# Set-up of the convolution's taps moved into the first input norm

### What is the reference?

```python
h = layer_norm(x, ln_in_g, ln_in_b)               # x: (16, 2048, 1024) float32
p = h @ w_in                                      # (1024, 9216)
q, k, v, z_sb, c_val, c_gate, z_cv, g_sb, g_cv = split(p)
o = stick_breaking_attention(q, k, v)             # 16 heads of 64, strictly causal
y_sb = (o * silu(z_sb)) @ w_sb_proj
u = causal_depthwise_conv(c_val * sigmoid(c_gate), conv_w, conv_b)   # 31 taps, per channel
u = silu(layer_norm(u, conv_ln_g, conv_ln_b))
y_cv = (u * silu(z_cv)) @ w_cv_proj
merged = sigmoid(g_sb) * y_sb + sigmoid(g_cv) * y_cv
y = layer_norm(2 ** 0.25 * h + merged @ w_out, ln_g, ln_b)
```

### What was edited?

The set-up has no barrier any more, and the engines go on into the first norm. Its scratch lies behind the norm's tiles, from byte 51,200 of the scratch tile on, and the tap matmuls write to two banks of the value product. ScalarE, not VectorE, copies the taps into `wP`, in eight activations in step 4 of the norm's loop, and TensorE waits for them ahead of its first value product. VectorE makes the masks in step 8. The three vectors are no longer spread by matmuls: ScalarE issues twelve DMAs in step 8, each of which fills 32 partitions of `cvec` with 32 elements each, read 128 bytes apart.

```diff
-        cwrow = uview(36864, 1024, F32)
-        cvrow = uview(40960, 1024, F32)
-        cwrep = uview(0, NG * 128, F32)
+        cwrep = uview(51200, NG * 128, F32)
+        cwrow = uview(67584, 1024, F32)
...
         def sp_prog(e):
             e.dma_start(out=cwrow[0:31, :], in_=conv_w).then_inc(s_cwld, 16)
-            for i, v in enumerate((conv_b, cln_g, cln_b)):
-                e.dma_start(out=cvrow[i:i + 1, :], in_=v.rearrange("(o n) -> o n", o=1)).then_inc(s_cvld, 16)
-            barrier(e, 1)
...
         def pe_prog(e):
             e.wait_ge(s_ident, 2)
-            e.wait_ge(s_rep, 2)
+            e.wait_ge(s_rep, 1)
             for g in range(NG):
-                ins = e.matmul(out=lg[0][:, g * 32: g * 32 + 31], lhsT=cwrep[0:31, g * 128:(g + 1) * 128],
+                ins = e.matmul(out=po[g // 16][:, g % 16 * 32: g % 16 * 32 + 31], lhsT=cwrep[0:31, g * 128:(g + 1) * 128],
                                rhs=rev_free(ident32[0:31, 0:31]), start=True, stop=True)
             ins.then_inc(s_cwps, 1)
-            for g in range(NG):
-                ins = e.matmul(out=po[1][:, g * 4: g * 4 + 3], lhsT=cvrep[0:3, g * 128:(g + 1) * 128],
-                               rhs=ident32[0:3, 0:3], start=True, stop=True)
-            ins.then_inc(s_cwps, 1)
-            barrier(e, 1)
...
                         for half in range(2):
+                            if tb == 0 and s == 0:
+                                e.wait_ge(s_wpc, 4)
                             if tb == 0:
                                 e.wait_ge(s_wv[half], 16 * (s + 1))
...
         def act_prog(e):
-            barrier(e, 1)
...
                 for k in range(NB + 6):
+                    if s == 0 and k == 4:
+                        e.wait_ge(s_cwps, 1)
+                        for a in range(NPH):
+                            for h in range(2):
+                                ins = e.activation(out=wP3[32 * a:32 * (a + 1), 16 * h:16 * (h + 1), NPH - 1 - a:NPH - 1 - a + 31],
+                                                   in_=po[h][32 * a:32 * (a + 1), :].rearrange("p (g j) -> p g j", g=16)[:, :, 0:31],
+                                                   func=AF.Copy)
+                            ins.then_inc(s_wpc, 1)
+                    if s == 0 and k == 8:
+                        for i, v in enumerate((conv_b, cln_g, cln_b)):
+                            for a in range(NPH):
+                                e.dma_start(out=cvec[32 * a:32 * (a + 1), i * NG:(i + 1) * NG],
+                                            in_=v.rearrange("(g c) -> c g", g=NG), allow_slow_non_contiguous=True).then_inc(s_cvld, 16)
...
         def dve_prog(e):
...
-            e.wait_ge(s_cvld, 48)
-            e.tensor_copy(out=cvrep[0:3, :].rearrange("p (g a c) -> p g a c", g=NG, a=NPH),
-                          in_=free_ap(cvrow[0:3, :], 0, [[32, NG], [0, NPH], [1, 32]])).then_inc(s_rep, 1)
...
-            e.wait_ge(s_cwps, 1)
-            lg3 = lg[0][:, :].rearrange("p (g j) -> p g j", g=NG)
-            for a in range(NPH):
-                e.tensor_copy(out=wP3[32 * a:32 * (a + 1), :, NPH - 1 - a:NPH - 1 - a + 31],
-                              in_=lg3[32 * a:32 * (a + 1), :, 0:31])
-            e.wait_ge(s_cwps, 2)
-            e.tensor_copy(out=cvec[:, :].rearrange("p (i g) -> p i g", i=3),
-                          in_=po[1][:, 0:128].rearrange("p (g i) -> p g i", g=NG)[:, :, 0:3].rearrange("p g i -> p i g"))
-            barrier(e, 1)
...
+                    if s == 0 and k == 8:
+                        masks()
```

### What did one profiled run look like?

How to read it: one execution, slowest core, us unless ns; L and a number is a source line. 1 busy time by engine, 2 the same in 40 slices (tenths; PEclk the granted TensorE clock), 3 DMA queues, 4 the chain that set the end, 5 groups by cost and what they waited for, 6 DMA issues and landing times.

```text
span 2653.7 us, 40645 instructions; the slowest of 8 cores (2625.2 to 2653.7 us)
## 1 busy us (share of the span) xinstructions
PE 2036.1 (77%) x11720; PEld 949.9 (36%) x11720; DVE 1959.7 (74%) x1344; ACT 1203.3 (45%) x1707; POOL 1858.2 (70%) x1385
## 2 busy tenths in 40 slices
PE   4977777767776997669939777777687769955896
PEld 4433333333333443224414333333333334422342
DVE  3668988888985544847874888988798945556588
ACT  1755555645653323412236655555556613333122
POOL 1558887879875557637854788888799837674477
PEclk9998988988988998789969888888889989979998
DMA  5558997889885533564574679887989844445663
GB/s 115 110 80 144 153 150 119 141 147 148 131 154 107 96 72 64 118 192 146 172 187 79 108 126 171 145 139 120 145 147 153 167 82 88 93 75 108 193 190 120
DMA packets 764732, 344.69 MB, mean 130 GB/s; under 512 B 683076, under 2 KB 724036, under 8 KB 764518
## 3 DMA queue, kind: packets, MB, share of 16 engines
q1 hardware_dynamic: 621286, 258.18, 46.2%
q0 software_dynamic: 124800, 50.34, 17.0%
q10 hardware_dynamic: 18432, 33.56, 4.2%
HBM read 182.59 MB, written 58.72 MB: 91 GB/s over the span
## 4 chain that ended last, share of the span: by engine, by line
PE 47%; DMA 12%; issue 10%; DVE 9%; SPq 8%; ACT 6%; POOL 5%; POOLq 2%; DVEq 0%; ACTq 0%
PE po L645 13%; PE lg L645 11%; DMA R<-U 9%; DVE U L1056 7%; PE po L688 4%; PE lg L810 4%; SPq L467 4%; SPq L487 4%; PE po L754 4%; PE po L827 3%; POOL U L575 3%; ACT U L903 3%; PE lg L718 3%; PE po L784 2%; PE lg L784 2%
## 5 line engine op out<-in xcount | busy, mean ns | idle before, releaser
L1056 DVE TENSOR_TENSOR_SCAN U<-U,po 128x1536 f32<-128x1536 f32 (+15 forms) x512 | 1189.7, 2398 | 195.4 <-ACT U L903 195.3
L575 POOL TENSOR_TENSOR U<-U 128x1536 bf16<-128x1536 f32 (+15 forms) x512 | 1015.4, 1998 | 181.7 <-DVE U L1056 138.8
L903 ACT ACTIVATE U<-lg 128x1024 f32<-128x1024 f32 (+3 forms) x640 | 545.1, 900 | 41.9 <-PE lg L724 21.3
L645 PE MATMUL po<-hT,wsA 128*128 128x512 bf16 x1824 | 470.4, 411 | 20.8 <-ACT sg L966 15.7
L754 PE MATMUL po<-R 128*64 128x256 bf16 (+1 forms) x2304 | 181.5, 314 | 218.6 <-DMA R<-U 199.1
L645 PE MATMUL lg<-hT,wsA 128*128 128x512 bf16 x1248 | 294.1, 394 | 59.3 <-ACT sg L966 51.0
L718 PE MATMUL lg<-U 64*128 64x512 bf16 (+3 forms) x1280 | 224.4, 374 | 145.1 <-ACT U L903 141.7
L645 PEld LDWEIGHTS po<-hT,wsA 128*128 128x128 bf16 x1824 | 177.0, 104 | 258.0 <-issue 98.2
L645 PE MATMUL po<-hT,U 128*128 128x512 bf16 x1024 | 259.7, 403 | 0.0
L754 PEld LDWEIGHTS po<-R 128*64 128x64 bf16 x2304 | 150.1, 128 | 246.2 <-issue 244.6
L645 PEld LDWEIGHTS lg<-hT,wsA 128*128 128x128 bf16 x1248 | 124.8, 101 | 225.2 <-issue 92.7
(11 more groups left out here) (108 smaller groups left out, 2602.8 us busy)
## 6 DMA issues: line engine op xcount, KB each, us to landing
U<-x SPq DMA_DIRECT2D x64, 512.0 KB, 7.1
U<-gates SPq DMA_DIRECT2D x64, 512.0 KB, 4.2
wsA<-w_in POOLq DMA_DIRECT2D x96, 256.0 KB, 6.5
gates<-sg ACTq DMA_DIRECT2D x64, 256.0 KB, 3.5
gates<-R ACTq DMA_DIRECT2D x64, 256.0 KB, 3.6
y<-U SPq DMA_DIRECT2D x32, 512.0 KB, 5.5
U<-w_in POOLq DMA_DIRECT2D x8, 1024.0 KB, 10.8
R<-U SPq DMA_TRANSPOSE x512, 4.1
```

Source lines behind the costliest of these rows:

```text
L575: e.tensor_tensor(out=wb[2 * n + hh], in0=PiX[n][:, hh, 0:L], in1=PiX[n][:, hh, 1:L + 1], op=ALU.subtract).then_inc(s_sub, 1)
L645: ins = e.matmul(out=acc, lhsT=wt[:, kc, :], rhs=rhs3[:, kc, t4 * 512:(t4 + 1) * 512], start=(kc == 0), stop=(kc == NCH - 1))
L903: e.activation(out=PiX[n][:, :, 1 + p_ * 512: 1 + p_ * 512 + m], in_=lg[nqk % 2][:, :].rearrange("p (h k) -> p h k", h=2)[:, :, 0:m], func ...
L1056: e.tensor_tensor_scan(out=PiX[n][:, hh, 1:L + 1], data0=PiX[n][:, hh, 1:L + 1], data1=zb, initial=1.0, op0=ALU.mult, op1=ALU.max).then_in ...
```

### What were the times without the change?

| what | value |
|---|---|
| time, median of 3 runs | 2659.47 us (2651.19 to 2804.55) |
| profiled execution, span of its slowest core | 2653.7 us (cores: 2625.2 to 2653.7) |
| busy TensorE / VectorE / ScalarE / GpSimd | 2036.1 / 1959.7 / 1203.3 / 1858.2 us |
| granted TensorE clock, by core | 0.897 to 0.906 |
| the same in each stretch from 0 to 140 us | 1.00 |
| share of the DMA engines' time, 0 to 10, 10 to 20, 20 to 40 us | 0.57, 1.05, at most 0.03 |

### Did it help?

New time over old: 0.9921, so faster.

The kernel took 2630.99 us against 2659.47 us before, each the median of five runs. In some runs of either kernel the cores of a die show a lower granted clock and a longer time, so the ratio, which leaves those out, does not follow from the two medians (28 us apart). The ratio is 0.9921, with a 95% interval from 0.9896 to 0.9946: of 2659.47 us that is 21 us less, between 14 and 28 us. The kernel is faster, clear of the noise and by less than 2%. The profiled execution has a span of 2629.4 us; its cores run from 2592.4 to 2629.4 us.

What follows compares the result with a forecast made beforehand. Set-up was taken to hold back the norm's loads until 42.27 us, with TensorE then pacing the stage at 3.9 us per block. Gaining 32 us and giving back 8 nets 24 us: 2,635 us forecast, range 2,615 to 2,653 us.

Steps and rivals of the forecast that it cites:

- The earlier start: Set-up and first norm: loads issued at about 2.5 us, first tile at 15 to 18, first value product at 36; gain 32 us.
- The price of an issue: ScalarE in the first norm: twelve DMA issues of 1,024 four-byte elements at 0.7 us each, 8 us in all.
- How the hold reaches TensorE: First norm: ScalarE has 0.68 us of slack per block, so most of the 8 us of issues stalls TensorE.
- The masks in VectorE's lead: First norm: the masks, put into the norm, fit into VectorE's lead; no cost in us was counted for them.
- The rival of crowded DMA engines: Element-wise loads hold ScalarE 5 us each, delaying tiles of x: 60 us stalled against 32 gained, about 2,688 us; no separate chance.
- The sum: Whole kernel: 32 us gained less 8 us given back is 24 us net, under 1%.
- all the rest of the program unchanged: Everything outside set-up and first norm was taken to keep its time, so the net stays 24 us.

### Why was the prediction right in its time and one term of its sum was too small?

**Main cause.** The gain is the earlier start of the first norm. Set-up and norm overlap, and the first value product begins at 36.4 us instead of 67.8 us (means of the eight cores), 31.4 us earlier. About half is given back: ScalarE, which evicts for the transposes in a stage that TensorE paces, is held for 14.6 us by the twelve element-wise DMA issues. From the first value product to the last eviction the stage takes 78.4 us instead of 62.8 us. So the stage ends 15.8 us earlier, and the measured gain is 21 us, with an interval from 14 to 28 us.

**The earlier start: right.** The prediction put the first tile of x at 15 to 18 us and the first value product at 36 us; they came at 18.2 us, just past that, and at 36.4 us. With SyncE's loads held back until the tap matmuls were done, and all else as changed, the product started at 53.7 us. So 17.3 us of the earlier start are overlap and 14.1 us the set-up without the vectors' matmuls, which had taken 13.79 us.

**The price of an issue: the step that failed.** The prediction took 0.7 us for an issue with 1,024 elements, 8 us in all. The trace shows 1.21 us each on the slowest core, and ScalarE held for 14.6 us in all (mean of the cores). With the twelve issues moved to SyncE the stage ended 14.7 us earlier, at 100.1 us, which is the whole loss. With contiguous rows, and the issues still on ScalarE, an issue took 0.50 us, the hold fell to 5.4 us and the stage ended 8.4 us earlier. So most of the hold comes from the many small elements, and even twelve issues of 32 rows each are not free. The count of elements does not set the price alone: the first issue of the row took 0.40 us with the same 1,024 elements. The profile's DMA queues show the elements; first before, then after:

```profile
q10 hardware_dynamic: 18432, 33.56, 4.2%
q10 hardware_dynamic: 30912, 33.61, 4.4%
```

That is 12,480 packets more, 12 x 1,024 and 16 more per load, for 0.05 MB. With contiguous rows the queue had 19,008 packets, 12 x (32 + 16) more than before. The Trainium skill, "DMA: Bandwidth & Descriptors", section "Rules for kernel authors", says that a strided last dimension becomes one descriptor per element; the count of packets agrees.

**How the hold reaches TensorE: right.** The prediction wrote that most of the hold would stall TensorE, as ScalarE has 0.68 us of slack per block. TensorE idled 11.33 us on the slowest core, and with the issues on SyncE the stage got back 14.7 us, which is all of the hold. The granted clock went down with the idle time: on that core it was 1.00 (2.4 GHz) until 56 us, 0.50 (1.2 GHz) from 58 to 66 us, and 1.00 again from 68 us on. It fell while TensorE stood idle and rose while it worked on the next block, whose value matmuls took 4.54 us instead of 3.62 us.

**The masks in VectorE's lead: right in their price.** Moved ahead of the norm, with the vectors on SyncE, they changed the stage's end by 0.2 us. In the changed kernel itself the hold had used up the lead: on the slowest core the chain that ended last ran through the masks for 7 us, and TensorE waited another 1.28 us behind them. Moved ahead with the issues still on ScalarE, they changed the stage's end by 0.3 us and its length from product to eviction by about 1 us.

**The rival of crowded DMA engines: did not happen.** The forecast's way to a slower kernel was loads that hold ScalarE for 5 us each and delay tiles of x. The longest single issue came to 4.60 us on the slowest core, but the mean was 1.21 us. From 35 us to the end of the norm no core's VectorE waited for a tile of x; its long wait, 12.1 us on the slowest core, was for ScalarE. With the same twelve loads on SyncE, behind the last tile of x, no wait of TensorE for a new block was over 0.6 us on any core.

**The sum.** 32 - 8 = 24 us was forecast; 31.4 - 15.6 = 15.8 us is what the stage shows, where 15.6 us is how much longer it takes from its first value product. So the stage fell 8 us short of the forecast, nearly all of it by the price of the issues. The ratio still gives 21 us, and the time came out 4 us below the forecast; that it came so close is in part luck, as the prediction held "all the rest of the program unchanged". In the profiled executions the mean span of the cores fell from 2638.0 to 2610.7 us. Of these 27 us, 15.8 us are the norm. Another 6.4 us are the attention stage behind it, which took 718.5 us instead of 724.9 us (means of the cores, from its first activation to the first one of the convolution) at a mean granted clock of 0.886 instead of 0.881. The last 5 us lie in the rest of the program, where the cores differ by more than that.

The attention stage also took part of a gain back. When SyncE issued the vectors and the norm ended another 14.7 us earlier, attention took 727.7 us, 9 us longer than with the change, at a granted clock of 0.875. Over the runs that the ratios rest on, four and three, the mean span was 2615.4 us with the change and 2605.4 us with the vectors on SyncE, so about 10 of the 14.7 us reached the end of the program. In attention the granted clock was 0.875 in both kernels with the vectors on SyncE and 0.881 to 0.887 in all others. Whether TensorE's idle time ahead of attention is the reason was not tried and stays open.

### What carries over to other kernels?

A set-up with a barrier ahead of the first loads delays all that follows: here 31 of its 42 us came off the first value product. Take the barrier away, put its scratch and banks where the first stage has none, and check what the stage's pace allows. Issuing a DMA takes time on the issuing engine, and more of it for many small pieces (1.21 us for 1,024 elements, 0.50 us for 32 rows, on ScalarE): give loads of single elements to a queue that has nothing to do (here SyncE before a barrier), or have the data contiguous. An engine with little slack in a paced stage is the wrong place for a dozen issues, even of contiguous rows. And what a stage gains need not reach the end of the program in full: of the 14.7 us that the norm got back with the vectors on SyncE, about 10 us did.

### What did the runs show of the hardware?

The price of an element-wise issue is not fixed. The first of the row took about 0.40 us on ScalarE, near the 0.35 us of a plain one, and later ones between 0.58 and 4.60 us; on SyncE, right behind the tiles of x, the same twelve took 25.4 us, up to 4.94 us each. What sets the later ones was not tried.

Small VectorE operations were slow beside GpSimd. VectorE's and GpSimd's timelines of the changed kernel:

```profile
62.21 2.50 DVE L1005 TENSOR_SCALAR trim<-U 64x128 bf16<-64x128 f32 x2
64.64 0.18 DVE L1007 TENSOR_SCALAR eye<-U 64x64 bf16<-64x64 f32 x1
...
65.37 2.43 DVE L1007 TENSOR_SCALAR eye<-U 64x64 bf16<-64x64 f32 x1
```

```profile
61.99 2.50 POOL L530 TENSOR_TENSOR U<-U 128x1024 bf16<-128x1024 f32 x1 [14.93 <-ACT U L852]
...
65.38 2.36 POOL L530 TENSOR_TENSOR U<-U 128x1024 bf16<-128x1024 f32 x1
```

The mask of 64x64, 0.17 to 0.18 us in the set-up of the kernel before, took 2.43 us beside GpSimd's addition and ended within 0.1 us of it; the other one of that shape, begun at 64.64 us between two additions, took 0.18 us. All masks took 7.2 us from 62.21 us on. The Trainium skill, "SBUF — State Buffer", section "Who interferes with whom", says that VectorE and GpSimd share a pair of ports which one of them holds for a whole instruction, for copies and `tensor_scalar` in VectorE's two-port modes among others; these rows agree. It cost little here: with the masks moved ahead of the norm the stage ended 0.3 us earlier.
